# Expert-weight loads moved to the end of the output products, 64-row gate products and a rebuilt tail in a hybrid decoder block

## The diff under test

- The recurrence gates: the weights lie without the zeros, `lru_wa` and `lru_wi` blocks side by side, and there is one product on rows 0 to 63 and one on rows 64 to 127 instead of two on 128 rows; ScalarE then takes the sigmoids in four half-height pieces.
- SyncE loads `w1`/`w3` of the third slot as soon as the output products are done, ahead of the waits for the router and for the first gathered rows, instead of behind them. The gather buffer moves, and its clearing waits for the first stored chunk alone.
- In front of the first job, TensorE makes one filler product instead of two, and before the third index sum instead of behind it.
- The tail: `p` is transposed and split in two halves, before the last but one and before the last pair; the first two of the eight row blocks of the gate weight are split ahead of the last pair, the others behind it, with the copies of `pu` in between; the norm's gain is multiplied into the gate weight, so that `x` is split directly from its transposes, by halves; the experts' rows are read back and added by halves; the last chunk's norm and store are made by halves.

Declarations and counts that only follow from this are left out:

```diff
-        wa_bd = at("wa_bd", o, [P, NB, P]); o += 4 * K
-        wi_bd = at("wi_bd", o, [P, NB, P]); o += 4 * K
+        w_ai = at("w_ai", o, [P, NB, P]); o += 8 * K
...
-        st_wa = at("st_wa", o, [P, P]); o += 512
-        st_wi = at("st_wi", o, [P, P]); o += 512
+        st_ai = at("st_ai", o, [P, P]); o += KIB
...
@@ -128,7 +126,7 @@
...
-        rows_sb = at("rows_sb", 180 * K, [P, NK, P])
+        rows_sb = at("rows_sb", 172 * K, [P, NK, P])
...
+        pT_hi = at("pT_hi", 144 * K, [P, NPK, T], F32R)
...
-        N_MID = NPK
+        MID_HIGH, MID_LOW = NPK + 2, NPK + 2
...
@@ -346,13 +346,14 @@
...
             sp.wait_ge(wout_done, NC)
+            for i in range(4):
+                load(2, i)
             sp.wait_ge(lgT_done, 2)
-            sp.wait_ge(n2_stored, 16 * NC)
+            for c in range(NC):
+                sp.wait_ge(n2_stored[c], 16)
             sp.wait_ge(rows_loaded, 16)
             for i in (4, 5):
                 load(0, i)
-            for i in range(4):
-                load(2, i)
             for i in (4, 5):
                 load(1, i)
...
-            sp.wait_ge(y_free, jobs + START)
+            sp.wait_ge(y_stored, jobs * 16)
             sp.wait_ge(down1_done, jobs)
-            for c in range(NC):
+            for h, landed in enumerate((yg_first, yg_loaded[0])):
+                cs = slice(HALF * h, HALF * (h + 1))
+                for t in range(2):
+                    sp.dma_start(yg[0][t][:, cs], y_rows[T * t:T * t + P, cs]).then_inc(landed, 16)
+            for c in range(1, NC):
...
+            for j in range(2):
+                cs = slice(HALF * j, HALF * (j + 1))
+                sp.wait_ge(out_ready, NC + j)
+                sp.dma_start(out[0, T - P:T, cs], o_sb[NC - 1][:, cs]).then_inc(stored, 16)
+            sp.wait_ge(stored, 16 * (NC + 1))
...
         def _(pool):
...
-            for dst, src in ((wa_bd, A["lru_wa"]), (wi_bd, A["lru_wi"])):
+            for i, src in enumerate((A["lru_wa"], A["lru_wi"])):
                 w = src[0].rearrange("(b two) i j -> two i b j", two=2)
                 for h in range(2):
-                    pool.dma_start(dst[h * HB:(h + 1) * HB, :, h * HB:(h + 1) * HB], w[h]).then_inc(lruw_loaded, 16)
+                    to = (i + h) % 2
+                    pool.dma_start(w_ai[h * HB:(h + 1) * HB, :, to * HB:(to + 1) * HB], w[h]).then_inc(lruw_loaded, 16)
...
+                pool.wait_ge(gates_done, b * 2 + START)
...
-                nc.gpsimd.tensor_copy(st_wa[:], wa_bd[:, bass.ds(b, 1), :].rearrange("p a b -> p (a b)")).then_inc(staged, 1)
-                nc.gpsimd.tensor_copy(st_wi[:], wi_bd[:, bass.ds(b, 1), :].rearrange("p a b -> p (a b)")).then_inc(staged, 1)
+                nc.gpsimd.tensor_copy(st_ai[:], w_ai[:, bass.ds(b, 1), :].rearrange("p a b -> p (a b)")).then_inc(staged, 1)
...
@@ -461,8 +467,10 @@
...
-            pool.wait_ge(n2_stored, 16 * NC)
+            pool.wait_ge(n2_stored[0], 16)
             nc.gpsimd.memset(rows_sb[:], 0.0).then_inc(rows_cleared, 1)
+            for c in range(1, NC):
+                pool.wait_ge(n2_stored[c], 16)
...
@@ -589,11 +597,15 @@
...
-                act.wait_ge(staged, b * 3 + 3)
-                act.wait_ge(gates_done, b + 1 + START)
-                nc.scalar.activation(tmp["r"][:], bank[5][:], ACT.Sigmoid, bias=par_of("lru_ba")).then_inc(ri_sig, 1)
-                nc.scalar.activation(tmp["i"][:], bank[6][:], ACT.Sigmoid, bias=par_of("lru_bi")).then_inc(ri_sig, 1)
-                act.wait_ge(ri_sig, b * 2 + 1 + START)
+                act.wait_ge(staged, b * 2 + 2)
+                act.wait_ge(gates_done, b * 2 + 2 + START)
+                lower, upper_half = slice(0, HB), slice(HB, P)
+                ba, bi = (st_par[:, pi[n]:pi[n] + 1] for n in ("lru_ba", "lru_bi"))
+                for dst, bias, flip in ((tmp["r"], ba, 0), (tmp["i"], bi, 1)):
+                    for h, rows in enumerate((lower, upper_half)):
+                        src = bank[5 + h][(lower, upper_half)[(h + flip) % 2], :]
+                        nc.scalar.activation(dst[rows, :], src, ACT.Sigmoid, bias=bias[rows, :]).then_inc(ri_sig, 1)
+                act.wait_ge(ri_sig, b * 4 + 2 + START)
...
-                    nc.scalar.activation(gate_hi[:, k, :], gate_raw[:, k, :], ACT.Copy).then_inc(ple_hi, 1)
-
+                    nc.scalar.activation(gate_hi[:, k, :], gate_raw[:, k, :], ACT.Copy,
+                                         scale=par[:, pi["ple_norm"], k:k + 1]).then_inc(ple_hi, 1)
...
+            def high_p(k):
+
+                act.wait_ge(p_T, k + 1)
+                nc.scalar.activation(pT_hi[:, k, :], bank[5][:], ACT.Copy).then_inc(pT_hi_ready, 1)
+
+            next_pair = act.value_load(job_at_i[0:1, PAIRS - 2:PAIRS - 1], min_val=PAIRS - 2, max_val=MAX_JOBS)
+            with act.Fori(0, next_pair) as g:
+                job(g)
+            high_p(0)
             last_pair = act.value_load(job_at_i[0:1, PAIRS - 1:PAIRS], min_val=PAIRS - 1, max_val=MAX_JOBS)
-            with act.Fori(0, last_pair) as g:
+            with act.Fori(next_pair, last_pair) as g:
                 job(g)
+            high_p(1)
 
...
-            for i in range(N_MID):
+            for i in range(MID_HIGH):
                 split_high_ple(i)
             jobs = act.value_load(job_at_i[0:1, PAIRS:PAIRS + 1], min_val=PAIRS, max_val=MAX_JOBS)
             with act.Fori(last_pair, jobs) as g:
                 job(g)
...
+
+            def copy_pu(c):
+
+                act.wait_ge(pu_done, c + 1)
+                for j in range(2):
+                    nc.scalar.activation(pu[:, c, HALF * j:HALF * (j + 1)], bank[2 * (c % 2) + j][:], ACT.Copy).then_inc(pu_ready, 1)
+
+            split_high_ple(MID_HIGH)
+            split_high_ple(MID_HIGH + 1)
+            copy_pu(0)
+            for i in range(MID_HIGH + 2, N_PLE):
                 split_high_ple(i)
+            copy_pu(1)
+            copy_pu(2)
+            copy_pu(3)
...
             def high3(c):
 
-                act.wait_ge(h3_ready, 2 * c + 2)
+                if c == 0:
+                    act.wait_ge(rows_loaded, jobs * 16 + 32)
                 if c >= 2:
                     act.wait_ge(gate_done, 2 * (c - 1))
-                nc.scalar.activation(h3T_hi[c % 2][:], h3[:], ACT.Copy).then_inc(h3T_hi_ready, 1)
+                for h in range(2):
+                    act.wait_ge(x2_T, 2 * c + h + 1)
+                    nc.scalar.activation(h3T_hi[c % 2][:, 4 * h:4 * h + 4, :].rearrange("p k t -> p (k t)"), bank[6 + h][:],
+                                         ACT.Copy).then_inc(h3T_hi_ready, 1)
...
                 for j in range(2):
+                    if c == NC - 1 and j == 1:
+                        act.wait_ge(x3_ready, 2 * c + 1)
+                        act.wait_ge(squares3, NC)
+                        act.wait_ge(squares4, c)
+                        nc.scalar.activation(junk3[:, 0:HALF], x[:, c, 0:HALF], ACT.Square, accum_out=stat[:, 61:62]).then_inc(squares4, 1)
...
+                if c == NC - 1:
+                    act.wait_ge(squares4, c + 1)
+                    nc.scalar.activation(junk3[:, HALF:D], x[:, c, HALF:D], ACT.Square, accum_out=stat[:, 47:48]).then_inc(squares4, 1)
+                    act.wait_ge(squares4, c + 2)
+                    act.wait_ge(half_square, 1)
+                    nc.scalar.activation(stat[:, 51:52], stat[:, 47:48], ACT.Sqrt, bias=stat[:, 62:63],
+                                         scale=1.0 / D).then_inc(std4_ready, 1)
+                    return
...
                 k = i - NPK
...
-                tt(lo, raw_w, hi.bitcast(F32), ALU.subtract).then_inc(ple_lo, 1)
+                if i < NPK:
+                    tt(lo, raw_w, hi.bitcast(F32), ALU.subtract).then_inc(ple_lo, 1)
+                else:
+                    stt(lo, raw_w, par[:, pi["ple_norm"], k:k + 1], hi.bitcast(F32), ALU.mult, ALU.subtract).then_inc(ple_lo, 1)
+
+            def low_p(k):
+
+                dve.wait_ge(pT_hi_ready, k + 1)
+                tt(pT_lo[:, k, :], bank[5][:], pT_hi[:, k, :].bitcast(F32), ALU.subtract).then_inc(pT_lo_ready, 1)
...
                 select(3, pair_of(3))
...
+                next_pair = dve.value_load(job_at_i[0:1, PAIRS - 2:PAIRS - 1], min_val=PAIRS - 2, max_val=MAX_JOBS)
+                with dve.Fori(0, next_pair) as g:
+                    job(g)
+                low_p(0)
                 last_pair = dve.value_load(job_at_i[0:1, PAIRS - 1:PAIRS], min_val=PAIRS - 1, max_val=MAX_JOBS)
-                with dve.Fori(0, last_pair) as g:
+                with dve.Fori(next_pair, last_pair) as g:
                     job(g)
-                for i in range(N_MID):
+                low_p(1)
+                for i in range(MID_LOW):
                     split_low_ple(i)
                 jobs = dve.value_load(job_at_i[0:1, PAIRS:PAIRS + 1], min_val=PAIRS, max_val=MAX_JOBS)
                 with dve.Fori(last_pair, jobs) as g:
...
-                    dve.wait_ge(yg_loaded[c], 32)
```

(138 more changed lines are left out.)

4 lines of the change are left out of this document (removed).

## What the kernel has to compute

```python
h = rmsnorm(x, mix_norm); z = h @ w_in                          # 1024 x 6144
xa = causal_depthwise_conv(z_lru, conv_w, conv_b)
r = sigmoid(einsum('bshi,hij->bshj', xb, w_a) + b_a)            # 16 blocks of 64 x 64
i = sigmoid(einsum('bshi,hij->bshj', xb, w_i) + b_i)
a = exp(-8 * r * softplus(-lam)); u = sqrt(1 - a**2) * i * xa   # linear recurrence over a, u
y_a = scan(a, u) * gelu(z_gate)
y_b = spatial_gating(gelu(z_sgu))
x = x + (sigmoid(m_a) * y_a + sigmoid(m_b) * y_b) @ w_out
# experts: group top-1 of 4, then top-2 of the group's 8, so 2 of 32 for a token
h = rmsnorm(x, ffn_norm)
hid = silu(h @ w1[e]) * (h @ w3[e])                             # 1024 x 256 each
x = x + sum(gate * hid @ w2[e])
# per-layer input embedding, final norm
g = sigmoid(rmsnorm(x, ple_norm) @ ple_gate_w)
x = x + g * (p @ ple_up_w)                                      # p is 512 x 256
out = rmsnorm(x, final_norm)
```

## Where the time went without the edit

| | |
|---|---|
| device time, median of 3 runs | 705.67 us (705.38 to 706.68) |
| the profiled execution: time, span | 707.22 us, 705.5 us |
| TensorE matmul busy | 660.8 us (94%) |
| VectorE / ScalarE / GpSimd busy | 348.9 / 282.4 / 95.7 us |
| mean granted TensorE clock | 0.982 of full speed |
| chain that ended last | PE 85%, DMA 4%, DVE 4%, ACT 3% |
| longest waits of TensorE for one cause | expert weights by DMA, 10.8 us in 3 waits |

### Its profile

How to read it: one execution, slowest core, us unless ns; L and a number is a source line. 1 busy time by engine, 2 the same in 40 slices (tenths; PEclk the granted TensorE clock), 3 DMA queues, 4 the chain that set the end, 5 groups by cost and what they waited for, 6 DMA issues and landing times.

```text
span 705.5 us, 9513 instructions
## 1 busy us (share of the span) xinstructions
PE 660.8 (94%) x3065; PEld 442.5 (63%) x3066; DVE 348.9 (49%) x641; ACT 282.4 (40%) x373; POOL 95.7 (14%) x151
## 2 busy tenths in 40 slices
PE   5999999999999999999989999999978799987995
PEld 4788778787887878788743444444433234446884
DVE  4553664656646556563677233332422223467564
ACT  7432558475574755652202122121221111245454
POOL 3000020220202202030011221112211111120000
PEclk9999999999999999999999999999999899998998
DMA  9423232333333332839229999999999999936002
GB/s 305 123 84 111 68 103 75 89 89 89 89 89 89 89 89 89 323 103 353 95 90 417 408 415 414 416 416 416 419 416 417 417 416 416 374 142 254 1 21 99
DMA packets 76306, 157.49 MB, mean 223 GB/s; under 512 B 6811, under 2 KB 49443, under 8 KB 68096
## 3 DMA queue, kind: packets, MB, share of 16 engines
q1 hardware_dynamic: 69584, 145.82, 54.8%
q0 software_dynamic: 6128, 9.35, 4.0%
q10 hardware_dynamic: 576, 2.10, 0.7%
HBM read 155.41 MB, written 14.16 MB: 240 GB/s over the span
## 4 chain that ended last, share of the span: by engine, by line
PE 85%; DMA 4%; DVE 4%; ACT 3%; SPq 2%; issue 2%; DVEq 0%
PE bank L1395 17%; PE bank L1219 17%; PE bank L1221 17%; PE bank L1220 17%; PE bank L1411 9%; DMA w<-in_expert_w_dram 4%; PE bank L1376 2%; ACT gate_hi L682 1%; PE bank L1269 1%; PE bank L1275 1%; PE bank L1270 1%; SPq L289 1%; ACT hidT L669 1%; PE bank L1402 1%; DMA x_res<-in_x_dram 1%
## 5 line engine op out<-in xcount | busy, mean ns | idle before, releaser
L1395 PE MATMUL bank<-w,gT 128*64 128x512 f32 x608 | 138.3, 607 | 10.8 <-DMA w<-in_expert_w_dram 10.8
L1219 PE MATMUL bank<-hT_hi,w_hi 128*128 128x512 f32 x320 | 128.7, 402 | 0.0
L1221 PE MATMUL bank<-hT_hi,w_lo 128*128 128x512 f32 x320 | 124.7, 390 | 0.0
L1220 PE MATMUL bank<-hT_lo,w_hi 128*128 128x512 f32 x320 | 124.5, 389 | 0.0
L1395 PEld LDWEIGHTS bank<-w,gT 128*64 128x64 f32 x608 | 51.1, 140 | 94.8 <-issue 80.7
L784 DVE TENSOR_TENSOR w_lo<-raw,w_hi 128x1024 fp32r<-128x1024 f32 x56 | 69.0, 1238 | 52.1 <-ACT w_hi L579 37.2
L1411 PE MATMUL bank<-w,hidT 128*64 128x512 f32 x304 | 69.4, 597 | 5.5 <-ACT hidT L669 5.4
L1062 DVE TENSOR_TENSOR hid<-sil,bank 128x256 f32<-128x256 f32 x19 | 8.0, 422 | 132.6 <-ACT sil L667 132.6
L1220 PEld LDWEIGHTS bank<-hT_lo,w_hi 128*128 128x128 f32 x320 | 60.1, 188 | 14.0 <-issue 1.9
L1219 PEld LDWEIGHTS bank<-hT_hi,w_hi 128*128 128x128 f32 x320 | 60.1, 188 | 13.8 <-issue 1.9
L1221 PEld LDWEIGHTS bank<-hT_hi,w_lo 128*128 128x128 f32 x320 | 60.1, 188 | 12.8
(11 more groups left out here) (265 smaller groups left out, 1013.3 us busy)
## 6 DMA issues: line engine op xcount, KB each, us to landing
w<-in_expert_w_dram SPq DMA_DIRECT2D x96, 1024.0 KB, 18.5
raw<-in_w_in_dram SPq DMA_DIRECT2D x48, 512.0 KB, 3.7
raw<-in_w_out_dram SPq DMA_DIRECT2D x8, 512.0 KB, 4.4
gate_raw<-in_ple_gate_w_dram SPq DMA_DIRECT2D x4, 1024.0 KB, 21.1
yg<-y_rows SPq DMA_DIRECT2D x8, 512.0 KB, 7.2
x_res<-in_x_dram SPq DMA_DIRECT2D x4, 512.0 KB, 5.1
n_rows<-n ACTq DMA_DIRECT2D x4, 512.0 KB, 2.7
out_dram<-o_sb SPq DMA_DIRECT2D x4, 512.0 KB, 2.6
```

What stands on the lines that cost most here:

```text
L1219: mm(dst, hi_s, hi_m, start=start, stop=False)
L1220: mm(dst, hi_s, lo_m, start=False, stop=False)
L1221: return mm(dst, lo_s, hi_m, start=False, stop=stop)
L1395: last = mm(bank[0][rows[e], :], gT[:, k, rows[e]], w13[s][e][:, :, k, :], start=(k == 0), stop=(k == NK - 1))
```

## Measured

The edit saved 1.4% of the run time.

The changed kernel takes 697.41 us (median of 4 runs, 696.38 to 699.22); the kernel before took 706.17 us beside it. The ratio is 0.986 (95% interval 0.9835 to 0.989): faster by 8 to 12 us, where 16.5 us were forecast. The profiled execution has a span of 697.5 us, against 705.5.

What follows compares the result with a forecast made beforehand. TensorE was taken to bound the mixing blocks and most of the rest, with 10.8 us of weight waits in the expert stage and a tail chained over several engines. 6.9 + 4 + 1.1 + 3.5 + 1 = 16.5 us gave 689.0 us, range 683 to 696.

Steps and rivals of the forecast that it cites:

- the gates: Recurrence gates: two 64-row products overlap as 64-column ones do, saving 0.86 us a block, 6.9 us over eight.
- the early loads: Third slot's 4 MB of weights leave on an idle queue; the last stalled pair starts about 4 us before 563.00.
- the filler products: In front of the first expert job: the filler product gives 1.1 us.
- The tail: Gate products about 7 us earlier through work done in advance, last job waits about 4 us; net 3.5 us.
- the 5 us of the prediction: When pair 3's load is released at 393.75 us, only about 5 us of loads were still queued.
- The halved last norm: At the kernel's end: the last norm and store, made by halves, give 1 us.

## Afterwards

### Why the prediction was wrong in size and right in direction

The change was forecast to save 16.5 us (689.0, range 683 to 696) and saved 8.8 us by the medians (697.41 against 706.17), 8.0 us by the two profiles. The direction held; three terms of the sum failed: the gates, the early loads and the filler products. The tail gained 1.4 us more than forecast, which hid a part of the miss.

**Main cause of the gain.** It is the rebuilt tail, and then the gates. From the last down product to the end the kernel before took 77.5 us in its profile (21.13 + 48.06 + 8.30) and the changed one 68.6 us (14.73 + 46.45 + 7.46), 8.9 us less, of which up to 3.2 us are paid beforehand, in a later last down product: 2.1 us of waiting in the last job, and 1.2 us for the transposes of `p`, which now stand between expert jobs. From the last pair of experts for whose weights TensorE waits to the end of the kernel, the three profiled kernels with the old tail took 141.5 to 144.5 us and the five with the new one 135.5 to 138.7 us, so the net gain of 5.7 us from before to after stands clear of that scatter. The gates gave 3.9 us in the profile: from the first gate product to the second product behind the last ones 207.37 us passed instead of 211.25, and with the gate products alone changed the kernel took 0.996 of before (0.9945 to 0.9976). The tail was not run alone, and of its parts only the splits ahead of the last pair were taken back; that it is worth more than the gates rests on the stretches.

**Gates: forecast 6.9 us, measured 3.9.** The step was that two 64-row products overlap, so that a pair costs 0.86 us instead of 1.72. The overlap is real: with every pair made three times, 16 added pairs cost 13.66 us, 0.854 us each. What failed is taking the price of a pair in a row of its like for the price of one pair between 128-row products. Going from 128-row products to 64-row products and back cost 0.09 to 0.11 us at each of four places, 0.4 us a block, and left 0.46 us of gain. The Trainium skill, page "TensorEngine Tiling (Array Packing)", section "Key Properties", says: "Changing tiling mode (not just tile) drains the TensorE". The trace agrees as far as each change costs time, 0.4 us for the way in and out; a drain itself is not seen in it. The evidence that the prediction used, 16 products of 64 columns in 6.87 us, could not show this cost: there one product of the kind follows the other.

**Early loads: forecast 4 us, measured 0.9.** The weights of the third slot were loaded earlier, and the prediction saw that the next load, that of the fourth pair of experts (pair 3), waits for the second job of the first pair, at 393.75 us, and that most of the lead would become an empty queue. It took 5 us of loads as still queued at that moment. With the early loads alone, pair 3's load left at 393.75 us again, the DMA engines stood at shares of 0.13, 0.27 and 0.06 in the 9 us before it, and from there to the last pair of experts for whose weights TensorE waits 168.26 us passed instead of 169.25. That stretch was 168.1 to 168.3 us in all six profiled kernels with the early loads, whatever else differed, and 168.65 us with the gates alone, so the gain is 0.3 to 1.1 us by the kernel it is held against. The size that failed is the backlog. Before, the last load ahead of pair 3 was issued at 373.45 us and took 25.4 us to land, so it landed 5 us behind pair 3's issue, and those are the 5 us of the prediction. An empty queue also has to fill again, for which the sum left 1 us: in the first 2 us behind pair 3's load the DMA engines moved 106 GB/s instead of 376, and over 30 us 392 instead of 415, 0.7 MB or some 1.7 us less. As an estimate from these numbers, the 1.0 us that was gained (0.4 MB at 415 GB/s) and this 0.7 MB make 1.1 MB, or 2.7 us of loads, that really stood ahead: the 5 us to the last landing were not a backlog of 5 us. The whole kernel took 0.9992 of before (0.9977 to 1.0007) with these loads alone.

**Filler products: forecast a gain of 1.1 us, measured a loss of 1.5.** Ahead of the first job TensorE made two products that nobody uses; taking one away and moving the other ahead of an index sum was to bring the first job forward. The job started 90.08 us behind the last gates of the recurrence, and 90.08 us with the fillers put back. Something else set the start: the profile shows 1.72 us of issue between the last index sum and the job's first product, time in which TensorE waits for nothing that the profile shows. It may be its sequencer reading the loop bounds, which no run tests. The fillers had filled that gap. Without them TensorE stood, its granted clock was 0.67 and then 0.77 of full speed in the next two stretches of 3 us, which is a mixture of the 1.2 and the 2.4 GHz level, and the first 32 up products took 8.74 us instead of 7.09. With the fillers back the next weight load (that of pair 3, released by the second job) followed the first job's start after 19.82 us instead of 21.34. That the whole kernel then profits isn't shown: it took 0.9894 of before (0.9857 to 0.9931), the changed kernel 0.9862 (0.9835 to 0.989).

**Tail: forecast 3.5 us net, measured 4.9.** That ScalarE and VectorE would wait for the gate rows ahead of the last pair, and the last job with them, was right, and it cost 2.1 us of waiting instead of 4: ScalarE began these splits at 620.24 us, 19.7 us after SyncE began issuing their loads. The gate products then came 6.4 us sooner behind the last down product. Of this, 3.3 us are the transposes and the split of `p`, which no longer stand ahead of the first up product (it followed the last down product after 3.2 us before, at once now); 0.9 us are the up products, which ran in part at a low clock before (0.57 from 632 to 636 us, 1.00 now); and 2.2 us are the stretch from the first transpose of the new `x` to the gate products, 2.6 us instead of 4.8, where the work goes by halves and the multiplication by the norm's gain is gone. The gate products ran 1.6 us shorter: the granted clock was 0.57 in their first 4 us before, and 1.00 now. Splitting all rows of the gate weight behind the last pair, instead of two ahead of it, took the wait away, and TensorE then waited 2.93 us for a copy behind six splits; the kernel took 0.9864 of before (0.9834 to 0.9894). The halved last norm gave 0.84 us, with 1 forecast.

**Not foreseen.** From the last gates of the recurrence to the first expert job the changed kernel took 0.7 us more. Ten filler products between two index sums took 7.13 us, against 6.23 before, with a granted clock of 0.50 from 358 to 364 us, where before it was 0.79 and 0.64 in the two stretches of 3 us from 361 us on. This isn't the early loads' doing: with the gates alone, where no load is early, the same ten took 7.09 us. The stretch moved between 89.2 and 90.4 us from kernel to kernel; why the clock fell at a different moment in each stays open.

The terms therefore end as 3.9 + 0.9 - 1.5 + 4.9 + 0.8 = 9.0 us, less 0.7 in the router's stretch and 0.25 at the start: 8.0 us, up to rounding.

### What to carry to other kernels

A half-array product costs half among its like, and more alone between full ones, where half of the gain was lost here: count the way into the mode and out of it, and put several such products side by side before counting on half the time. A load moved earlier is worth no more than the backlog that stood in front of the first load which cannot move, less what the emptied queue needs to fill again, so look for the release that comes last (here the second job of the first pair) and at the queue's share just before it. Filler products that stand where TensorE could not start its next work anyway cost nothing, and may be what holds the clock for the products behind them.

### What the runs showed of the hardware

- A float32 product of 128 rows by 128 columns on 512 columns holds TensorE 0.86 us; two of 64 rows on different row halves take 0.854 us together. Changing between the two kinds and back cost 0.4 us.
- From an empty queue, the stretch from the fourth pair's load to the last pair for whose weights TensorE waits took 168.1 to 168.3 us in six kernels, at some 415 GB/s: here the loads set its length, and TensorE's gains ahead of it only moved its start.
- In the 2 us behind the issue of a load, the DMA engines moved 106 GB/s where the queue had been empty, and 376 GB/s where loads were still in flight.
- A wait of 3.54 us in the last job was followed by down products of 5.00 us instead of 3.65 (granted clock 0.50 from 622 to 625 us), and 1.72 us without work ahead of the first job by up products of 8.74 instead of 7.09 (0.67 and 0.77 in two stretches of 3 us): a short wait was followed by 1.4 to 1.7 us more, with the clock low.
